# Output projection of the gated convolution: seven of its eight column pairs in Strassen's form

**Trace summary.** One profiled execution on the slowest core, in us unless ns is written; L12 is line 12 of the kernel. 1 busy time (PEld: TensorE's weight loads), 2 busy tenths in 40 slices (PEclk: granted clock), 3 DMA queues, 4 the chain that ended last, 5 costly groups with the idle time before them and its releaser, 6 DMA issues.

```text
span 2329.6 us, 31140 instructions
## 1 busy us (share of the span) xinstructions
PE 2292.6 (98%) x12121; PEld 1919.0 (82%) x12121; DVE 1572.5 (68%) x2133; ACT 952.5 (41%) x1573; POOL 276.3 (12%) x213
## 2 busy tenths in 40 slices
PE   8999999999999999999999899999999999999998
PEld 6888888888787778888877788888888888888776
DVE  6676767674455658733385699888988898533855
ACT  5233333323344437522244364444444445322444
POOL 4000000001010101001040330000000100010400
PEclk9999999999999999999999899999999999999999
DMA  5322222223322324442222246767676666423222
GB/s 205 100 78 82 77 81 77 81 79 99 109 91 73 91 67 160 158 168 94 96 71 66 82 154 172 200 191 199 189 199 190 190 189 204 159 91 117 68 68 91
DMA packets 96958, 288.42 MB, mean 124 GB/s; under 512 B 18336, under 2 KB 21568, under 8 KB 96832
## 3 DMA queue, kind: packets, MB, share of 16 engines
q1 hardware_dynamic: 88288, 255.74, 33.0%
q0 software_dynamic: 8064, 29.36, 7.2%
q10 hardware_dynamic: 480, 1.59, 0.2%
HBM read 275.63 MB, written 11.03 MB: 123 GB/s over the span
## 4 chain that ended last, share of the span: by engine, by line
PE 95%; DVE 3%; ACT 1%; issue 1%; DMA 0%; POOL 0%; DVEq 0%; SPq 0%; ACTq 0%
PE acc L1154 17%; PE acc L1156 17%; PE acc L1155 17%; PE m L1649 10%; PE acc L1649 5%; PE m L1654 5%; PE acc L1654 3%; PE acc L1512 2%; PE acc L1513 2%; PE acc L1517 2%; DVE weights_lo L1681 1%; PE m L1328 1%; PE m L1336 1%; PE acc L1382 1%; PE acc L1384 1%
## 5 line engine op out<-in xcount | busy, mean ns | idle before, releaser
L1154 PE MATMUL acc<-input_hi_lo,weights_hi 128*128 128x512 f32 (+1 forms) x1880 | 743.0, 395 | 11.2 <-DVE weights_lo L1681 10.5
L1156 PE MATMUL acc<-input_hi_lo,weights_lo 128*128 128x512 f32 (+1 forms) x1880 | 720.3, 383 | 0.0
L1155 PE MATMUL acc<-input_hi_lo,weights_hi 128*128 128x512 f32 (+1 forms) x1880 | 719.5, 383 | 0.0
L1681 DVE TENSOR_TENSOR weights_lo<-weights_raw,weights_hi 128x1024 fp32r<-128x1024 f32 x288 | 399.4, 1398 | 178.7 <-ACT weights_hi L610 177.9
L1154 PEld LDWEIGHTS acc<-input_hi_lo,weights_hi 128*128 128x128 f32 x1880 | 354.1, 188 | 90.0 <-issue 14.8
L1156 PEld LDWEIGHTS acc<-input_hi_lo,weights_lo 128*128 128x128 f32 x1880 | 353.7, 188 | 71.2
L1155 PEld LDWEIGHTS acc<-input_hi_lo,weights_hi 128*128 128x128 f32 x1880 | 354.5, 189 | 64.6 <-issue 1.9
L610 ACT ACTIVATE weights_hi<-weights_raw 128x1024 fp32r<-128x1024 f32 x288 | 299.1, 1058 | 189.6 <-PE acc L1156 156.6
L1649 PE MATMUL m<-input_hi_lo,weights_hi 128*128 128x512 f32 x672 | 169.3, 394 | 1.2 <-issue 0.9
L1649 PEld LDWEIGHTS m<-input_hi_lo,weights_hi 128*128 128x128 f32 x672 | 120.7, 189 | 24.3 <-issue 2.6
L990 ACT ACTIVATE weights_hi<-weights_raw 128x1024 fp32r<-128x1024 f32 x85 | 89.9, 1059 | 88.6 <-PE m L1654 43.9
(11 more groups left out here) (376 smaller groups left out, 3455.4 us busy)
## 6 DMA issues: line engine op xcount, KB each, us to landing
weights_raw<-in_ab_w_in SPq DMA_DIRECT2D x126, 512.0 KB, 3.5
weights_raw<-in_c_w_in SPq DMA_DIRECT2D x73, 512.0 KB, 4.6
work<-in_c_w_in SPq DMA_DIRECT2D x42, 512.0 KB, 3.7
weights_raw<-in_m_w_kv SPq DMA_DIRECT2D x32, 512.0 KB, 3.6
weights_raw<-in_ab_w_out SPq DMA_DIRECT2D x32, 512.0 KB, 4.4
weights_raw<-in_m_w_q SPq DMA_DIRECT2D x32, 512.0 KB, 3.5
weights_raw<-in_c_w_out SPq DMA_DIRECT2D x32, 512.0 KB, 4.3
weights_raw<-in_c_w_in POOLq DMA_DIRECT2D x29, 512.0 KB, 7.5
```

Of the source, the lines that this page charges most:

```text
L1154: pe.matmul(out, w_hi[:, o:o + P], hi(kt), start=kt == first_kt, stop=False)
L1155: pe.matmul(out, w_hi[:, o:o + P], lo(kt), start=False, stop=False)
L1156: last = pe.matmul(out, w_lo[:, o:o + P], hi(kt), start=False, stop=kt == last_kt)
L1681: TTO(w_lo[:, s * CW:(s + 1) * CW], raw[:, c * CW:(c + 1) * CW], w_hi[:, s * CW:(s + 1) * CW].bitcast(F32), ALU.subtract).then_inc(lo_read ...
```

**Old kernel.**

| what | value |
|---|---|
| time, median of 3 | 2331.9 us (2331.59 to 2333.74) |
| the profiled execution | 2331.37 us, span 2329.6 us |
| PE busy | 2292.6 us (98%) |
| DVE / ACT / POOL busy | 1572.5 us (68%) / 952.5 us (41%) / 276.3 us (12%) |
| chain that ended last | PE 95%, DVE 3%, ACT 1%, issue 1% |
| HBM read | 275.63 MB, 123 GB/s over the span |

**Reference program.**

```python
def conv_mixer(h, w_in, conv_w, w_out):
    u, b_gate, c_gate, z = jnp.split(h @ w_in, 4, axis=-1)
    y = b_gate * causal_depthwise_conv(c_gate * u, conv_w)
    return (y * jax.nn.silu(z)) @ w_out

# in reference(), layer 1:
h = rms_norm(x, norm_pre[layer])
y = conv_mixer(h, c_w_in[o], c_conv[o], c_w_out[o])
x = x + rms_norm(y, norm_post[layer])
h = rms_norm(x, xattn_norm_pre[layer])
```

**Change tried.** One pair of result tiles of the output projection stays direct; the other seven are computed in Strassen's form, with the routines of the input projection. For this, behind the last direct input split, VectorE forms the turned inputs of this projection (per half b: four sums of 128x1024 and three low parts, then two fourth low parts, with high parts by ScalarE). The results are summed by VectorE straight into the result tiles, ScalarE squares two tiles per pair, and GpSimd issues the two adding DMAs of each pair between its additions of squares. The turned inputs again lie in the place of the residual, so the residual (4 MB) is loaded back in two halves while the last pair runs, not while the first direct pairs run. The weights of seven pairs are laid out on the host by halves. Chunk numbers behind the projection shift, and the accumulator banks of the last projection with them.

```diff
-C_Q1, P_Q1 = C_OUT1 + 32, P_OUT1 + 8
+C_Q1, P_Q1 = C_OUT1 + 4, P_OUT1 + 1
...
-S_PAIRS = 28
+S_PAIRS, OUT_PAIRS = 28, 7
 S_CHUNKS = 7 * S_PAIRS
+S_ALL = 7 * (S_PAIRS + OUT_PAIRS)
...
+        turned_o = nc.alloc_sbuf_tensor_at("turned_third_out", [P, KT * T // 2], F32R, offset=work_at + 4 * (KT + 1) * T)
+        third_out = work[:, (KT + 1) * T:(KT + 9) * T]
+        fourths_out = lambda b: Y[:, 4 * T:6 * T].rearrange("p (k n) -> p k n", n=HT) if b else four(Y, 8, 0)
+        sq_out = lambda k: (Y[:, (14 + k % 2) * T:(15 + k % 2) * T] if k < 12 else cq[:, (k % 2) * T:(k % 2 + 1) * T])
+        out_corner = lambda n, f, h: Y[:, (2 * n + f) * T + h * HT:(2 * n + f) * T + (h + 1) * HT]
+        corner = lambda q, f, h: corner_of(q % 4, f, h) if q < S_PAIRS else out_corner(q - S_PAIRS + 1, f, h)
...
-            for n in range(8):
-                for c in (0, 2, 1, 3) if n == 0 else range(4):
-                    if n == 0:
-                        q = S_PAIRS - 2 + c % 2
-                        sp.wait_ge(s_lo, 7 * q + (5 if c < 2 else 3))
-                        sp.wait_ge(s_sum["S4" if c < 2 else "S2"], q + 1)
-                    load(dram["c_w_out"], 4 * n + OUT1_TILES[c] // 4, C_OUT1 + 4 * n + c)
-                    if (n, c) == (0, 2):
-                        sp.wait_ge(s_used, 7 * (S_PAIRS - 1) + 2)
-                        sp.wait_ge(y_kept, 16 * 4)
-                        for k in range(KEPT_Y):
-                            sp.dma_start(y_tile(k), dram["y_kept"][k]).then_inc(y_back[k], 16)
-                if n == 0:
-                    sp.wait_ge(s_used, 7 * (S_PAIRS - 1) + 5)
+            for c in (0, 2, 1, 3):
+                after_pairs(S_PAIRS, c)
+                load(dram["c_w_out"], OUT1_TILES[c] // 4, C_OUT1 + c)
+                if c == 2:
+                    sp.wait_ge(s_used, 7 * (S_PAIRS - 1) + 2)
+                    sp.wait_ge(y_kept, 16 * 4)
+                    for k in range(KEPT_Y):
+                        sp.dma_start(y_tile(k), dram["y_kept"][k]).then_inc(y_back[k], 16)
+            for q in range(S_PAIRS, S_PAIRS + OUT_PAIRS):
+                s_loads(q)
+            for c in (0, 2, 1, 3):
+                j, kt0 = opening_chunk(c)
+                after_pairs(S_PAIRS + OUT_PAIRS, c)
+                load(dram["m_w_q"], 16 + 4 * j + kt0 // 4, C_Q1 + c)
+                if c == 2:
                     sp.wait_ge(x_kept, 16 * KT)
-                    for k in range(KT):
+                    sp.wait_ge(s_used, S_ALL - 7 + 3)
+                    for k in range(8):
                         sp.dma_start(xt(k), dram["x_kept"][k]).then_inc(x_back, 16)
-            sp.wait_ge(s_lo, S_CHUNKS)
+            sp.wait_ge(s_used, S_ALL - 7 + 5)
+            for k in range(8, KT):
+                sp.dma_start(xt(k), dram["x_kept"][k]).then_inc(x_back2, 16)
+            sp.wait_ge(s_lo, S_ALL)
...
-            out_phase(2, C_OUT1, P_OUT1, 4)
+
+            def turned_high_out(b, n):
+
+                if n == 0:
+                    act.wait_ge(turn_in, 8 + 4 * b + 2)
+                    to, of = four(turned_x, 4 * b, 0), before_first(b)
+                elif n == 1:
+                    act.wait_ge(turn_in, 8 + 4 * b + 3)
+                    to, of = four(turned_x, 4 * b + 8, 0), before_second(b)
+                elif n == 2:
+                    act.wait_ge(turn_in, 8 + 4 * b + 1)
+                    to, of = four(turned_o, 4 * b, 0), four(third_out, 4 * b, 1)
+                else:
+                    act.wait_ge(turn_in, 16)
+                    act.wait_ge(chunk_used, C_OUT1 + 4)
+                    to, of = four(H_hi, 4 * b, 1), fourths_out(b)
+                act.activation(to, of, ACT.Copy, scale=-1.0 if n == 1 else 1.0).then_inc(turn_hi, 1)
+
+            def out_squares(k, ready):
+
+                act.wait_ge(*ready)
+                if k > 1:
+                    act.wait_ge(*OG(f"a{k - 2}", 2))
+                act.activation(sq_out(k), yt(k), ACT.Square).then_inc(*OA.did(f"s{k}"))
+
+            def wino_out():
+
+                OA.round(2)
+                for n in (2, 0, 1):
+                    turned_high_out(0, n)
+                for i in range(S_CHUNKS, S_CHUNKS + S_SLOTS):
+                    s_split(i)
+                for n in (2, 0, 1):
+                    turned_high_out(1, n)
+                for i in range(S_CHUNKS, S_ALL):
+                    q, pos = divmod(i, 7)
+                    n = q - S_PAIRS + 1
+                    product_copy(i, [(turn_lo, 16)] + ([OG("a11", 2)] if n == 7 else []))
+                    if i > S_CHUNKS and i + 2 < S_ALL:
+                        s_split(i + 2)
+                    if n == 1 and pos in (1, 2):
+                        turned_high_out(pos - 1, 3)
+                    if pos in (2, 3):
+                        k = 2 * n - 4 + pos
+                        if n == 7 and pos == 2:
+                            act.wait_ge(s_used, S_ALL - 7 + 2)
+                        out_squares(k, (acc_free, 2 * (P_OUT1 + 1)) if n == 1 else (s_ev, evacs(q - 1, "C21")))
+                    if i >= S_ALL - 2:
+                        act.wait_ge(s_used, i)
+                        split(C_Q1 + i - S_ALL + 2)
+                q = S_PAIRS + OUT_PAIRS - 1
+                out_squares(14, (s_ev, evacs(q, "C12")))
+                out_squares(15, (s_ev, evacs(q, "C21")))
+                act.wait_ge(s_used, S_ALL)
+                split(C_Q1 + 2)
+            wino_out()
...
-            out_phase(2, C_OUT1, P_OUT1, 4, lambda kt: YV(f"lo{kt}"))
+            NM.round(2)
+            for c in range(4):
+                chunk(C_OUT1 + c, P_OUT1, OUT1_TILES[c], KT - 1, ready=lambda kt: YV(f"lo{kt}"), first_kt=OUT1_TILES[0])
+            for q in range(S_PAIRS, S_PAIRS + OUT_PAIRS):
+                for pos in range(7):
+                    wino_product(q, pos)
+            pe.wait_ge(*OG("a13", 2))
+            ss_part(acc_sq, True, False).then_inc(*NM.did("last0"))
...
-                dve.wait_ge(acc_free, 2 * (P_OUT0 + 8, P_O0 + 8, P_OUT1 + 8, P_O1 + 8)[r])
+                dve.wait_ge(acc_free, 2 * (P_OUT0 + 8, P_O0 + 8, P_OUT1 + 1, P_O1 + 8)[r])
+                scaled(0)
                 if r == 2:
-                    dve.wait_ge(x_back, 16 * KT)
-                scaled(0)
+                    dve.wait_ge(x_back, 16 * 8)
...
-            out_phase(2, C_OUT1, P_OUT1, 4)
+
+            def turned_sums_out(b):
+
+                (low0, low1), (high0, high1) = ([four(Y, 4 * b + k, h) for h in range(2)] for k in (0, 8))
+                dve.wait_ge(s_used, S_CHUNKS)
+                for k in range(4 * b, 4 * b + 4):
+                    dve.wait_ge(y_back[k], 16)
+                TTO(four(third_out, 4 * b, 1), high1, low1, ALU.subtract).then_inc(turn_in, 1)
+                TTO(before_first(b), low0, low1, ALU.subtract).then_inc(turn_in, 1)
+                dve.wait_ge(turn_in, 8 + 4 * b + 2)
+                TTO(before_second(b), high1, before_first(b), ALU.add).then_inc(turn_in, 1)
+                dve.wait_ge(turn_in, 8 + 4 * b + 3)
+                TTO(fourths_out(b), before_second(b), high0, ALU.subtract).then_inc(turn_in, 1)
+
+            def turned_low_out(b):
+
+                for n in (2, 0, 1):
+                    of = four(third_out, 4 * b, 1) if n == 2 else (before_first, before_second)[n](b)
+                    home_, k = (turned_o if n == 2 else turned_x), 4 * b + (0, 8, 0)[n]
+                    dve.wait_ge(turn_hi, 8 + 3 * b + (2, 0, 1).index(n) + 1)
+                    if n == 1:
+                        dve.wait_ge(turn_in, 8 + 4 * b + 4)
+                    STT(out=four(home_, k, 1), in0=of, scalar=-1.0 if n == 1 else 1.0,
+                        in1=four(home_, k, 0).bitcast(F32), op0=ALU.mult, op1=ALU.subtract).then_inc(turn_lo, 1)
+
+            def fourth_low_out(b):
+                dve.wait_ge(turn_hi, 14 + b + 1)
+                TTO(four(H_lo, 4 * b, 1), fourths_out(b), four(H_hi, 4 * b, 1).bitcast(F32), ALU.subtract).then_inc(turn_lo, 1)
+
+            def take_out():
+                dve.wait_ge(chunk_used, done_at(P_OUT1))
+                for j in range(2):
+                    dve.tensor_copy(yt(j), bank(P_OUT1, j)).then_inc(acc_free, 1)
+
+            def wino_out():
+                turned_sums_out(0)
+                turned_low_out(0)
+                for i in range(S_CHUNKS, S_CHUNKS + S_SLOTS):
+                    s_split(i)
+                turned_sums_out(1)
+                turned_low_out(1)
+                take_out()
+                for i in range(S_CHUNKS, S_ALL):
+                    if i > S_CHUNKS:
+                        evacuate_product((i - 1) // 7, (i - 1) % 7)
+                        if i + 2 < S_ALL:
+                            s_split(i + 2)
+                    q, pos = divmod(i, 7)
+                    if pos in (0, 2):
+                        weight_sum(q, ("S2", "S4")[pos // 2])
+                    if q == S_PAIRS and pos in (1, 2):
+                        fourth_low_out(pos - 1)
```

(125 more changed lines are left out.)

10 lines of the change are left out of this document (6 added, 4 removed).

**After the run.** Slower: a run takes 1.1% more time than it did.

The changed kernel takes 2357.4 us (median of 4 runs, 2356.37 to 2358.62); the kernel of before, run beside it, takes 2332.1 us. The ratio is 1.0109, with a 95% interval of 1.0094 to 1.0123: slower by 1.1%, 25.3 us. The prediction was 2330.5 us with a range up to 2337.

The account below looks back on a forecast made before the run. The prediction took TensorE to bound the kernel in the direct pairs of this projection. Its terms, -13.8 for the form, +10.4 for the entry and +1.5 for the end, summed to -1.9 us: 2330.5 us, range 2325 to 2337.

Parts of the forecast that it names:

- The saving of 13.8 us for seven pairs: Output projection: seven direct pairs' 151.1 us become 137.3 us in Strassen's form, 13.8 us less, all on the path.
- VectorE catches up: After the first Strassen pair: VectorE recovers, with 36.13 us of work in 39.23 us, and less here without the convolution.
- The entry: First Strassen pair: VectorE forms turned inputs no longer hidden behind direct pairs; end at 2029.3 instead of 2018.9, 10.4 us lost.
- the forecast wait of 6 us: First Strassen pair, second product: its second-half low part comes behind four more sums, at about 2011; some 6 us wait.
- The end: Projection's end: VectorE sums the last product before ScalarE squares it, one weight split precedes the norm; 1.5 us, residual just in time.
- The half microsecond for a fallen clock: After the long wait in the first Strassen pair: the clock may fall and slow matmuls, weighed at half a microsecond.
- The strongest way to the other side: Fallen clock, plus residual's 4 MB delaying opening weight chunk and GpSimd's tail additions: 8 us more, 2338 us; slower by over 0.2%: 0.18.

**Why the prediction was wrong.**

The main cause: in Strassen pairs two to seven of the output projection GpSimd issued the adding DMAs of a pair only behind its additions of the squares of the pair before. The squares stood behind weight splits on ScalarE, and these waited for the adding DMAs issued before and for VectorE's weight sums behind them. That closed a ring of square, addition, DMA, weight split, weight sums, split and square, longer than TensorE's work: 22.9 us per pair instead of 19.6, 20.2 us in all. With the DMAs issued one pair earlier and nothing else changed, the six pairs took 117.4 us instead of 137.65, and the kernel 2336.25 us instead of 2357.4.

Point by point:

- **The saving of 13.8 us for seven pairs, with VectorE the only engine to watch behind the first of them.** This step failed. It took the 19.6 us of a pair from the input projection, where GpSimd only issues adding DMAs and adds no squares, and asked whether VectorE had the time. That VectorE catches up was right: with the DMAs one pair earlier TensorE is busy for all of six pairs at 19.57 us. But GpSimd had got a second job between the DMAs, the additions, which wait for squares that ScalarE does behind the weight splits of the same pair, and the prediction had no term and no rival for it in these pairs. GpSimd was busy for only 31.9 of the 137.65 us: a share of 23% that hides a chain.
- **The size of the saving itself** was too small for another reason. The end of the projection was taken at 2150.4 us from the chain of waits, which leaves TensorE there for the sum of squares; the last direct matmul ends at 2152.8. The seven direct pairs took 153.3 us, and seven at 19.57 us take 137.0: a saving of 16.3 us.
- **The entry, 10.4 us lost in the first Strassen pair**, forecast to last 30.0 us because VectorE forms the turned inputs in the open. Right: it took 30.1 us, with the forecast wait of 6 us (6.04) ahead of the second half of the second product. VectorE was busy for 29.76 of these 30.11 us, and the last product of the pair began at 2028.91, just behind the sum of VectorE that ended at 2028.81. With this forming cut to a few columns and the products fed plain input tiles the pair took 19.5 us, and the kernel was 9.8 us faster.
- **The end, 1.5 us for VectorE's last sum and one weight split, the residual arriving in time.** Wrong. From the last product to the opening matmul it took 16.3 us, against 6.6 before: 9.7 us more, where 1.5 us were forecast. Of this, 6.1 us go back to the order of the loads. The second weight chunk of the query projection stood behind 2 MB of the residual and kept ScalarE idle for 8.4 us, with the last two squares behind its split. With all four first chunks loaded ahead of the residual and nothing else changed the hand-over took 10.2 us and the kernel 2350.89 us. The other 3.6 us are, by the rows of the trace, mostly the longer way: a narrow set of matmuls for the squares that had run inside the projection (0.95 us), a weight split of VectorE ahead of the statistics (1.2 us), and eight matmuls of the norm, behind the waits of this stretch, at a granted clock of 0.50, the lower of the two levels, instead of 1.00 (2.08 us for 1.16).
- **The half microsecond for a fallen clock** was no large matter in the first pair. Right behind the wait of 6 us the granted clock was 0.50 from 2012.98 to 2014.85, the lower level (1.2 of 2.4 GHz), and it was 1.00 again from 2016.39. The eight matmuls of 256 columns in between took 1.70 us for 1.11. TensorE's own work in the pair came to 21.73 us for 19.53; the pair still ended where VectorE's work let it.
- **The strongest way to the other side, 2338 us: the fallen clock, and the returning residual delaying the opening weight chunk and GpSimd's additions.** The residual did delay an opening weight chunk, but that is the smaller part, 6.5 us of the time. Neither the size nor the main mechanism of the loss was in it.

The terms as measured: -16.3 for the form, +10.5 for the entry, +20.2 for GpSimd's ring, +9.7 for the hand-over, +2.2 already there before the first Strassen pair; together 26.3, against 26.4 us between the spans. With GpSimd's order and the load order mended the kernel took 2329.68 us beside 2332.7 for the kernel of before (ratio 0.9990, 0.9980 to 0.9999), and 2319.92 us with the forming of the inputs cut as well. So the cheaper form is real: the last kernel lies 12.8 us below the 2332.7 of before, and with the 3.3 us that its hand-over takes longer this comes to 16.1, beside the 16.3 of the stretches. Even in good order the entry (10.6 us) and the longer hand-over (3.3 us) give most of it back.

VectorE's weight sum beside GpSimd's addition took 2.32 us, and 1.22 us when the addition was cut to 8 columns. The Trainium skill, on the page "SBUF — State Buffer", section "Who interferes with whom", says that a VectorE instruction with two SBUF inputs contends with a GpSimd instruction that reads SBUF. The trace agrees: both operations are of that kind, and they overlap in time where VectorE's takes 2.32 us. Here this made the ring 1.1 us longer per pair but cost nothing with the DMAs issued early.

**What to carry to other kernels.**

When a routine is used again in a new place, list for each engine what else stands in its queue there, and follow one period through the queues, from one load to the load that the next period needs; an engine busy for a quarter of the time can still set the pace, if it issues a load behind work that waits, by way of the other engines' queues, for the load before. An operation can stand late in a queue although its data are ready. Issue such loads one period earlier than they seem to be needed, and small loads that open the next stage ahead of bulk loads with slack. Read the end of a stage from its last matmul, not from the chain of waits, which may leave the engine earlier.

**What the runs showed that was not expected.**

- The adding DMA that was issued late also landed later. The second one, 512 KB, took 7.4 us (median) to land when issued one pair earlier and 10.7 us in its late place. There SyncE's loads are released at the same time: while one such DMA was on its way, for 11.0 us, the DMA engines were busy for 92% and moved 236 GB/s; while one of the early ones was, for some 7.5 us, it was 81% and 138 GB/s. The Trainium skill, on the page "DMA: Bandwidth & Descriptors", section "Issuing engines are not separate DMA queues", says that DMAs from different engines end up on the same 16 DMA engines and interleave; the two landing times agree with that, though no run here moved SyncE's loads alone.
- The ring needed to lose only some 3 us to vanish nearly: GpSimd's additions made narrow took 18.4 us off the six pairs, the DMAs issued earlier 20.2 us, by different links.
- In one of the pairs the squares on ScalarE started 7.5 us behind the sum that completed their tiles (2088.63 and 2081.15). Whether squares placed ahead of the weight splits would open the ring too, no run tried.
